# A four-part decoder kernel: raw rows in the mixers' norms, a gather of two fp16 parts, two weight slots over early-dying buffers

## The chip, the core and the metric

The kernel runs on one core of a Trainium2 chip, as one launch. The metric is the device time in microseconds, median of the runs. The engines are named as in the profile: PE (TensorE, matmuls and transposes), DVE (VectorE), ACT (ScalarE), POOL (GpSimd), SP (SyncE, which only asks for loads here). All weights come from HBM in fp32, once each, about 150 MB.

## What is computed

256 tokens of width 1024 pass two layers. Cut to what matters here:

```
h = x
for layer in (0, 1):
    h = h + mixer[layer](rms_norm(h, mix_norm[layer]))      # 0: mLSTM + attention, 1: sparse attention
    h = h + hier_moe(rms_norm(h, ffn_norm[layer]))          # 16 experts, 2 per token
return rms_norm(h, final_norm)

rms_norm(x, g) = x * rsqrt(mean(x * x) + eps) * g           # rstd, one factor per token
mixer: z = x_normed @ w_in; ... rotary, attention ...; y @ w_out
hier_moe: out += combine[:, e] * ((silu(x @ w1[e]) * (x @ w3[e])) @ w2[e])
```

The factor rstd is one number per token, so it can be put on the rows before a product or on its result.

## The kernel before

Every engine runs an instruction list of its own, written out by hand; the order within it is the order of the code, and semaphores join them. PE's products write the eight banks of PSUM. A planner (`Jobs`) hands out banks in turn and remembers who must have emptied a bank. `Z0_ORDER` and `Z1_ORDER` set PE's order in the two mixers: `("z", i)` is the i-th projection of 256 columns, in fp32.

**Loads.** SP asks for 1 MB at a time into a ring of 12 slots (`plan_load`), 17 in the MoE parts, where four pieces of `arena` and `xT` serve as well (`SPARE`). A slot is asked for when what lay in it has been used (`released`); SP's list is in order, so a load that must wait holds up those behind it. Before the change the spare slots come last in the first round, since they hold data of the mixer until its output projection is done (`"mixed"`) or until the router's logits are (`"part"`).

**Norms.** Before a mixer (n = 0, 2) `norm(n)` goes: ACT squares and sums a tile of 128 tokens, POOL makes rstd of it, DVE and ACT scale the rows into `hs`, PE transposes `hs`, DVE and ACT move the transposed rows to `xT` and apply the gain. Before an MoE part (n = 1, 3) PE transposes the raw rows of `h`; rstd enters at the logits and, per expert slot, in `slot_rstds`, `silu` and `gated`.

**MoE.** The router picks two of 16 experts for each token. DVE works out the choice in some 25 small steps; meanwhile PE runs a few idle matmuls. `build_picks` makes a 0/1 matrix, and `gather(g)` multiplies the rows of h by it: four gathers in a layer, one for two pairs of experts each. So that a product with 0 or 1 returns fp32 exactly, h is split into three bf16 parts (`h_part`: the high halves of h, of the rest, and what is left), made by `rest` and `last` on DVE. Then for each of 8 pairs: `hidden_half` twice (w1, w3), `turn_hidden`, `down_half` twice (w2). The results of six pairs are stored to DRAM (`y_rows`) and gathered back by token with four indirect DMAs from POOL (`collect`); those of the last two are added by matmuls (`scatter_pair`). The adds to h end the layer (`h_updated`), and before the change SP asks for layer 1's first weights only after the rows have been gathered.

## Time and profile before

| | us |
|---|---|
| median of 3 runs (572.58 to 575.36) | 574.72 |
| the profiled execution, own time | 575.91 |
| its span | 574.1 |
| PE busy (share of the span) | 553.4 (96%) |
| DVE, ACT, POOL busy | 173.5, 129.7, 60.4 |
| mean DMA rate | 276 GB/s |

The span is the time from the first to the last instruction. The busy time of PE is modelled, since matmuls overlap. The mean clock granted to PE is 0.986 of full speed. The span falls into: mixer 0 to about 153 us, routing to 163, experts to 281, boundary to 287.6, mixer 1 to 438, routing to 448, experts to 565, final norm.

### The profile page before, as it was taken

What the parts mean: (1) busy time and instruction counts of PE and PEld (TensorE: products, weight loads), DVE (VectorE), ACT (ScalarE), POOL (GpSimd) and SP (SyncE); (2) the same over time, 40 slices, a digit from 0 to 9 for tenths busy, and PEclk for the clock granted to TensorE, in tenths of its full rate; (3) what the DMA queues carried; (4) which work ended last, traced back from release to release, by engine and by line L of the source; (5) the groups of instructions that cost most, each with busy time, mean ns of one, the idle gap of its engine ahead of it and who ended that gap; (6) DMA issues with size and microseconds to landing.
All of it is one profiled execution on the core that took longest, in us unless ns stands there. A gap on an engine that the chain in (4) does not pass through costs nothing.

```text
span 574.1 us, 7195 instructions
## 1 busy us (share of the span) xinstructions
PE 553.4 (96%) x2855; PEld 349.7 (61%) x2855; DVE 173.5 (30%) x474; ACT 129.7 (23%) x303; POOL 60.4 (11%) x99
## 2 busy tenths in 40 slices
PE   7999999999989999999799999999999899999994
PEld 4788888884554453533387788888645553535331
DVE  2242243220573111210512143436106721202024
ACT  4272221340210111121310201356202101021212
POOL 2100033210100000002101110045101000000020
PEclk9999999999999999999999997999999999999997
DMA  9997954343499999995799999320045999999952
GB/s 283 353 348 162 385 201 160 129 139 127 161 360 324 412 408 404 406 412 206 251 348 348 348 391 367 121 100 0 2 146 183 356 359 411 409 407 406 409 209 75
DMA packets 75088, 158.29 MB, mean 276 GB/s; under 512 B 11196, under 2 KB 44716, under 8 KB 74924
## 3 DMA queue, kind: packets, MB, share of 16 engines
q1 hardware_dynamic: 72108, 147.30, 71.4%
q10 hardware_dynamic: 1728, 6.29, 2.7%
q0 software_dynamic: 1216, 4.20, 2.2%
q8 instruction: 25, 0.41, 0.3%
q14 instruction: 11, 0.09, 0.1%
HBM read 150.43 MB, written 7.35 MB: 275 GB/s over the span
## 4 chain that ended last, share of the span: by engine, by line
PE 83%; DMA 6%; SPq 5%; DVE 2%; ACT 1%; issue 1%; POOL 1%; POOLq 0%; DVEq 0%; ACTq 0%
PE psum L451 71%; PE psum L1809 8%; SPq L527 5%; DMA ring<-in_w_in_dram 3%; PE psum L455 3%; DMA ring<-y_rows,slot_row 1%; DMA y_rows<-arena 1%; PE psum L1934 1%; ACT hs L773 1%; POOL ring L743 1%; ACT xT L799 0%; DVE h L1547 0%; SPq L499 0%; DVE arena L1334 0%; SPq L494 0%
## 5 line engine op out<-in xcount | busy, mean ns | idle before, releaser
L451 PE MATMUL psum<-ring,arena 128*64 128x512 f32 (+2 forms) x832 | 197.3, 562 | 0.0
L451 PEld LDWEIGHTS psum<-ring,arena 128*64 128x64 f32 (+2 forms) x832 | 70.1, 141 | 108.0 <-issue 104.2
L451 PE MATMUL psum<-xT,ring 128*128 128x256 f32 x512 | 114.7, 385 | 1.9 <-DMA ring<-in_w_in_dram 1.9
L451 PEld LDWEIGHTS psum<-xT,ring 128*128 128x128 f32 x512 | 97.9, 193 | 17.5 <-DMA ring<-in_w_in_dram 2.2
L451 PE MATMUL psum<-arena 128*64 128x512 f32 (+5 forms) x404 | 86.6, 432 | 0.9 <-ACT arena L950 0.9
L451 PEld LDWEIGHTS psum<-arena 128*128 128x128 f32 (+2 forms) x404 | 49.7, 172 | 24.4 <-issue 19.6
L451 PE MATMUL psum<-ring,xT 128*128 128x256 f32 x256 | 56.7, 380 | 0.0
L799 ACT ACTIVATE arena<-psum 128x512 f32<-128x512 f32 (+6 forms) x54 | 24.4, 470 | 126.3 <-PE psum L451 125.7
L451 PEld LDWEIGHTS psum<-ring,xT 128*128 128x128 f32 x256 | 48.3, 190 | 6.8 <-issue 0.3
L1362 DVE SCALAR_TENSOR_TENSOR arena<-psum,arena 128x256 f32<-128x256 f32 x16 | 7.8, 485 | 145.8 <-ACT arena L937 145.8
L963 ACT ACTIVATE arena<-psum 128x512 f32<-128x512 f32 x32 | 18.9, 598 | 80.5 <-PE psum L451 68.6
L1809 PE MATMUL psum<-arena 128*128 128x256 bf16 x256 | 36.4, 273 | 0.0
L1104 DVE TENSOR_TENSOR hs<-arena,const 64x512 f32<-64x512 f32 x20 | 19.6, 978 | 40.1 <-ACT arena L799 39.9
L743 POOL DMA_INDIRECT ring<-y_rows,slot_row x8 | 7.9, 982 | 218.4 <-DMA y_rows<-arena 216.6
L1809 PEld LDWEIGHTS psum<-arena 128*128 128x128 bf16 x256 | 30.1, 144 | 0.0
L681 POOL TENSOR_TENSOR hs<-arena,const 128x512 f32<-128x512 f32 x10 | 13.4, 1340 | 135.6 <-ACT arena L799 135.6
L1358 DVE TENSOR_TENSOR arena<-psum,norm_gain 128x512 f32<-128x512 f32 x32 | 21.6, 690 | 19.3 <-PE psum L1809 19.3
L1809 PE MATMUL psum<-arena,h 128*128 128x256 bf16 x128 | 22.7, 276 | 2.2 <-DVE arena L1334 2.2
L773 ACT ACTIVATE hs<-h 128x1024 f32<-128x1024 f32 x10 | 10.5, 1055 | 57.7 <-DVE h L1228 49.0
L455 PEld LDWEIGHTS psum<-const,arena 128*128 128x128 f32 (+2 forms) x128 | 13.6, 135 | 15.8 <-issue 12.8
L721 POOL TENSOR_SCALAR arena<-arena 128x128 f32<-128x128 f32 (+1 forms) x40 | 19.0, 488 | 32.4 <-DVE arena L1130 32.3
L1228 DVE TENSOR_TENSOR h<-psum,h 128x512 f32<-128x512 f32 x8 | 5.5, 690 | 53.3 <-PE psum L451 53.3
(185 smaller groups left out, 376.2 us busy)
## 6 DMA issues: line engine op xcount, KB each, us to landing
ring<-in_moe_w_dram SPq DMA_DIRECT2D x104, 512.0 KB, 11.1
ring<-in_w_in_dram SPq DMA_DIRECT2D x24, 1024.0 KB, 11.9
ring<-in_moe_w_dram SPq DMA_DIRECT2D x20, 1024.0 KB, 11.6
arena<-in_moe_w_dram SPq DMA_DIRECT2D x20, 512.0 KB, 12.0
arena<-in_moe_w_dram SPq DMA_DIRECT2D x10, 1024.0 KB, 17.3
ring<-in_w_out_dram SPq DMA_DIRECT2D x8, 1024.0 KB, 12.1
y_rows<-arena ACTq DMA_DIRECT2D x12, 512.0 KB, 6.8
ring<-in_nsa_cmp_k_dram SPq DMA_DIRECT2D x4, 1024.0 KB, 12.0
```

Source lines behind the costliest of these rows:

```text
L451: return nc.tensor.matmul(o, lhsT, rhs, start=first, stop=last)
L455: return nc.tensor.transpose(o, i, ident[0:n, 0:n])
L527: sp.dma_start(dst, src).then_inc(slot_loaded[loads[name]["slot"]], 16)
L681: nc.gpsimd.tensor_tensor(cosd[i % 2].rearrange("p (a b) -> p a b", a=2), raw, c, ALU.mult)\
L721: ins = nc.gpsimd.tensor_scalar(p[:, a:b], p[:, a:b], arec[:, u % NPROB, t:t + 1], 1.0 if gate is None else gate[t], ALU.mult, ALU.mult)
L743: nc.gpsimd.indirect_dma_start(place(("y", layer, c))[:, t * D:(t + 1) * D], None, y_dram[layer][:, :], bass.IndirectOffsetOnAxis(ap=slot_ ...
L773: nc.scalar.activation(hs[:, tile, :], src, ACT.Square, scale=D ** -0.5, accum_out=ssq[:, n, tile:tile + 1]).then_inc(sq_done, 1)
L799: emptied(nc.scalar.activation(dst, b if src is None else src(b), ACT.Copy), name)
L963: nc.scalar.activation(y_sb[:, half * BANK:(half + 1) * BANK], bank_ap(half), ACT.Copy)\
L1104: ins = V.tensor_tensor(sn[dst].rearrange("p (a b) -> p a b", a=2), raw[src], s, ALU.mult)
L1358: V.tensor_tensor(xg[:, 2 * j:2 * j + 2, :], bank_ap(4 + j).rearrange("p (k s) -> p k s", k=2), gain, ALU.mult).then_inc(xg_ready, 1)
L1809: ins = nc.tensor.matmul(bank_ap(4 + k // 2)[:, (k % 2) * SG:(k % 2 + 1) * SG], h_part[i][:, t, k:D:KD], pick[:, t, :], start=i == 0 and t ...
```

## The change

It has three parts.

1. In the mixers' norms PE transposes the raw rows of `h`; no engine scales rows first. rstd is applied behind the projections: by ACT's scale where tokens lie on partitions (V, output gate, gates), and where tokens lie along columns by a row of rstd that PE makes with two matmuls of an all-ones matrix and a diagonal (`rstd_rows`). DVE multiplies with that row (`times_rstd`), and the rotary tables are scaled by it on POOL (`scale_tables`). The first loads are put in another order: constants first, the tap columns and gate weights only after the first projection's weights have landed.
2. The rows for the gather are scaled by rstd times 2^10 and split into two fp16 parts: the high one is written by POOL (tile 0) and ACT (tile 1), the low one by DVE (`low`). The gain takes the factor 2^-10. `slot_rstds`, `split_rstd` and `sum_rstd` fall away. The loop for overfull experts is changed alike.
3. The buffers that die early in the mixers (`qkT`, `rope_raw`, `q_raw`, `kk_raw`) now lie where two spare slots are, and those two come first in the MoE plan, as soon as the scores or rotations that read them are done (`raw_a`, `raw_b`). After layer 0's last expert load SP asks at once for the first two projections of layer 1 (`N_EARLY`), before the y rows are gathered; z3 of layer 1 moves ahead of the compression. The final gain is loaded into a ring slot at the end.

```diff
+UP = 2.0 ** 10
...
+        LATE_A, LATE_B = ARENA - 2 * SLOT, ARENA - SLOT
+        qkT = view(8 * T, (8, T), at=LATE_A)
+        rope_raw = view(8 * T, (8, T), at=LATE_B)
...
-        hs_rest = view(TT * D, (TT, D))
-        hs_last = view(TT * D // 2).bitcast(bf16).rearrange("p (t d) -> p t d", t=TT)
-        h_part = [h.bitcast(bf16)[:, :, 1::2], hs_rest.bitcast(bf16)[:, :, 1::2], hs_last]
+        pick = view(TT * SG // 2).bitcast(f16).rearrange("p (t s) -> p t s", t=TT)
+        h_part = [view(TT * D // 2).bitcast(f16).rearrange("p (t d) -> p t d", t=TT) for _ in range(2)]
...
-        q_raw = view(NH * T, (NH, T))
-        kk_raw = view(4 * T, (4, T))
+        q_raw = view(NH * T, (NH, T), at=LATE_A)
+        kk_raw = view(4 * T, (4, T), at=LATE_B)
...
-        N_BEFORE_CMP = 3
+        N_BEFORE_CMP, N_EARLY = 4, 2
...
-            for s in SPARE:
-                last_load[s] = ("part" if s == SPARE[-1] else "mixed", layer)
-            free_slots.extend(SPARE)
+            for s, kind in zip(SPARE, ("mixed", "mixed", "raw_a", "raw_b", "part")):
+                last_load[s] = (kind, layer)
+            free_slots[:] = SPARE[2:4] + free_slots + SPARE[0:2] + SPARE[4:]
...
-        Z1_ORDER = [("z", 0), ("z", 1), ("z", 2), ("cmp1", 0), ("cmp1", 1), ("fold", 0), ("fold", 1), ("z", 3),
-                    ("kcmp",), ("vcmp",), ("z", 4), ("z", 5), ("z", 6), ("cS",), ("gp", 1), ("z", 7), ("gate1",),
+        Z1_ORDER = [("z", 0), ("row", 1), ("z", 1), ("z", 2), ("z", 3), ("cmp1", 0), ("cmp1", 1), ("fold", 0),
+                    ("fold", 1), ("z", 4), ("kcmp",), ("vcmp",), ("z", 5), ("z", 6), ("cS",), ("gp", 1), ("z", 7), ("gate1",),
...
+                if kind == "raw_a":
+                    return jobs.at["cS" if layer else ("mS", MH - 1)]["filled"]
+                if kind == "raw_b":
+                    return rope_ready, 10 if layer else 4
...
+                if layer == 0:
+                    for i in range(N_EARLY):
+                        load_z(1, i)
...
+                    sp.wait_ge(slot_loaded[loads["z", 0, 0]["slot"]], loads["z", 0, 0]["loaded"])
+                    for dst, src in ((cols_raw[0:32, :], A["mlstm_conv_0"].rearrange("j (c p) -> (j c) p", p=P)),
+                                     (cols_raw[32:96, :], A["nsa_cmp_pos_1"].rearrange("a l d -> (a l) d"))):
+                        sp.dma_start(dst, src).then_inc(params_loaded, 16)
+                if i == 1:
...
+                    if n in (1, 3):
+                        pool.wait_ge(rstd_ready, 2 * n + b)
+                        nc.gpsimd.tensor_scalar(rstd_up[:, a:b], rstd[:, n, a:b], UP, 1.0, ALU.mult, ALU.mult)\
+                            .then_inc(rstd_up_ready, 1)
+                        if a == 0:
+                            pool.wait_ge(rstd_up_ready, n)
+                            nc.gpsimd.tensor_scalar(h_part[0][:, 0, :], h[:, 0, :], rstd_up[:, 0:1], 1.0,
+                                                    ALU.mult, ALU.mult).then_inc(high_ready[0], 1)
+                    if n in (0, 2):
+                        pool.wait_ge(rstd_ready, 2 * n + b)
+                        nc.gpsimd.tensor_scalar(hs[:, a, 0:P], ident, rstd[:, n, a:b], 1.0, ALU.mult, ALU.mult)\
+                            .then_inc(diag_ready, 1)
...
+            def scale_tables(layer):
+                pool.wait_ge(row_set, layer + 1)
+                nc.gpsimd.tensor_tensor(cos_r, C("cos"), rstd_row, ALU.mult).then_inc(rope_scaled, 1)
+                nc.gpsimd.tensor_tensor(sin_r, C("sin"), rstd_row, ALU.mult).then_inc(rope_scaled, 1)
+                pool.wait_ge(rope_scaled, 2 * (layer + 1))
...
+                act.wait_ge(rstd_up_ready, n + 1)
+                nc.scalar.activation(h_part[0][:, 1, :], h[:, 1, :], ACT.Copy, scale=rstd_up[:, 1:2])\
+                    .then_inc(high_ready[1], 1)
...
-            def rest(layer, t):
-                vec.wait_ge(h_updated, 8 * layer + 2 * t + 2)
-                V.tensor_tensor(hs_rest[:, t, :], h[:, t, :], h_part[0][:, t, :], ALU.subtract).then_inc(rest_ready, 1)
-
-            def last(layer, t, cols):
-                vec.wait_ge(rest_ready, 2 * layer + t + 1)
-                V.tensor_tensor(hs_last[:, t, cols], hs_rest[:, t, cols], h_part[1][:, t, cols], ALU.subtract)\
-                    .then_inc(last_ready, 1)
+            def low(layer, t):
+                vec.wait_ge(high_ready[t], layer + 1)
+                V.scalar_tensor_tensor(out=h_part[1][:, t, :], in0=h[:, t, :], scalar=rstd_up[:, t:t + 1],
+                                       in1=h_part[0][:, t, :], op0=ALU.mult, op1=ALU.subtract).then_inc(low_ready, 1)
...
-                last(layer, 0, slice(BANK, D))
...
+            def times_rstd(b):
+                b = b.rearrange("p (a t) -> p a t", a=2)
+                return V.tensor_tensor(b, b, rstd_row.unsqueeze(1).to_broadcast([P, 2, T]), ALU.mult)
...
+                times_rstd(wait_filled(vec, ("z", 0, i))).then_inc(z_scaled, 1)
+                if i == 0:
+                    b = wait_filled(vec, ("gp", 0))
+                    emptied(V.tensor_tensor(gate_part, b[:, 0:T], rstd_row, ALU.mult), ("gp", 0))
...
-                    if i == 1:
-                        rest(layer, 0)
-                    if i == 2:
-                        last(layer, 0, slice(0, BANK))
...
-                last(layer, 1, slice(0, D))
-                split_rstd()
+                low(layer, 1)
                 emptied(V.tensor_reduce(cf[0:1, 0:1], b[0:1, 2 * EXPERTS:3 * EXPERTS], AX, ALU.max), ("pos", layer))
+                vec.wait_ge(gain_scaled, 2)
...
-                pe.wait_ge(hsV_ready, n + 1)
+                wait_h(pe, n, 0)
                 for j in range(4):
                     b = open_bank(pe, ("x", n, j))
                     for k in (2 * j, 2 * j + 1):
-                        flip(b[:, (k - 2 * j) * T:(k - 2 * j) * T + P], hs[:, 0, k:D:KD])
-                pe.wait_ge(hsA_ready, n // 2 + 1)
-                pe.wait_ge(hsV_ready, n + 2)
+                        flip(b[:, (k - 2 * j) * T:(k - 2 * j) * T + P], h[:, 0, k:D:KD])
+                wait_h(pe, n, 1)
                 for j in range(4):
                     b = bank(("x", n, j))
                     for k in (2 * j, 2 * j + 1):
                         a = (k - 2 * j) * T + P
-                        ins = flip(b[:, a:a + P], hs[:, 1, k:D:KD])
+                        ins = flip(b[:, a:a + P], h[:, 1, k:D:KD])
                     fill(ins, ("x", n, j))
+
+            def rstd_rows(layer):
+                if layer == 0:
+                    pe.wait_ge(ones_set, 3)
+                b = open_bank(pe, ("row", layer))
+                for t in range(TT):
+                    pe.wait_ge(diag_ready, TT * layer + t + 1)
+                    ins = mm(b[:, t * P:(t + 1) * P], all_ones, hs[:, t, 0:P])
+                fill(ins, ("row", layer))
...
-                                                   start=i == 0 and t == 0 and k % 2 == 0, stop=i == 2 and t == TT - 1,
+                                                   start=i == 0 and t == 0 and k % 2 == 0, stop=i == 1 and t == TT - 1,
                                                    skip_group_check=True)
                         return ins
 
                     if g == 0:
+                        for t in range(TT):
+                            pe.wait_ge(high_ready[t], layer + 1)
                         for k in range(KD):
                             part(0, k)
-                        pe.wait_ge(rest_ready, 2 * (layer + 1))
-                        for k in range(KD):
-                            part(1, k)
-                        pe.wait_ge(last_ready, 3 * (layer + 1))
+                        pe.wait_ge(low_ready, 2 * (layer + 1))
                     for k in range(KD):
-                        for i in (2,) if g == 0 else range(3):
+                        for i in (1,) if g == 0 else range(2):
...
-                pe.wait_ge(rparts_ready, layer + 1)
-                slot_rstds(bank_ap(1)[:, 0:3 * GROUP_PAIRS], range(0, SG, S2)).then_inc(first_rstd, 1)
```

On PE the program begins so before; `norm(0)` transposes `hs`:

```order
L451 MATMUL psum<-xT 128x512 [waits warm_zeroed]
L451 MATMUL psum<-xT 128x512 x3
L455 MATMUL psum<-const,hs 128x128 [waits hsV_ready,first_loaded]
L455 MATMUL psum<-const,hs 128x128 x7
L455 MATMUL psum<-const,hs 128x128 [waits hsV_ready,hsA_ready]
L455 MATMUL psum<-const,hs 128x128 x7
L455 MATMUL psum<-const,cols_raw 128x96 [waits params_loaded]
L451 MATMUL psum<-xT,ring 128x256 [waits bank_emptied0,slot_loaded0]
```

and so after:

```order
L460 MATMUL psum<-xT 128x512 [waits warm_zeroed]
L460 MATMUL psum<-xT 128x512 x2
L464 MATMUL psum<-const,h 128x128 [waits x_loaded0,first_loaded]
L464 MATMUL psum<-const,h 128x128 x7
L464 MATMUL psum<-const,h 128x128 [waits x_loaded1]
L464 MATMUL psum<-const,h 128x128 x7
L460 MATMUL psum<-xT,ring 128x256 [waits bank_emptied0,slot_loaded0]
```

The transposes wait for the rows of x themselves, and the tap columns' transpose (`cols_raw`) is no longer ahead of z0.

On DVE, from the last adds of the output projection of layer 0 to the logits (L1250 before, L1309 after), before:

```order
L1228 TENSOR_TENSOR h<-psum,h 128x512 [waits bank_filled6]
L1228 TENSOR_TENSOR h<-psum,h 128x512 [waits bank_filled7]
L1059 TENSOR_TENSOR arena<-h 128x1024 [waits h_updated]
L1228 TENSOR_TENSOR h<-psum,h 128x512 [waits bank_filled0]
L1063 TENSOR_TENSOR arena<-arena 128x512 [waits rest_ready]
L1228 TENSOR_TENSOR h<-psum,h 128x512 [waits bank_filled1]
L1063 TENSOR_TENSOR arena<-arena 128x512 [waits rest_ready]
L1072 COPY xT<-psum 128x4x128 [waits bank_filled4]
L1072 COPY xT<-psum 128x4x128 [waits bank_filled5]
L1059 TENSOR_TENSOR arena<-h 128x1024 [waits h_updated]
L1250 SCALAR_TENSOR_TENSOR arena<-psum,rstd,router_b 128x20 [waits small_loaded,rstd_ready,bank_filled0]
```

and after:

```order
L1291 TENSOR_TENSOR h<-psum,h 128x512 [waits bank_filled7]
L1291 TENSOR_TENSOR h<-psum,h 128x512 [waits bank_filled0]
L1291 TENSOR_TENSOR h<-psum,h 128x512 [waits bank_filled1]
L1291 TENSOR_TENSOR h<-psum,h 128x512 [waits bank_filled2]
L1125 COPY xT<-psum 128x4x128 [waits bank_filled5]
L1125 COPY xT<-psum 128x4x128 [waits bank_filled6]
L1117 SCALAR_TENSOR_TENSOR arena<-h,rstd_up,arena 128x1024 [waits high_ready0]
L1309 SCALAR_TENSOR_TENSOR arena<-psum,rstd,router_b 128x20 [waits small_loaded,rstd_ready,bank_filled1]
```

The subtractions between the adds are gone; one operation on 1024 columns stands ahead of the logits, and it waits for POOL's high part.

On SP, from the last expert loads of layer 0 on, before:

```order
L527 DMA ring<-in_moe_w1_0_dram 128x1024 [waits hid_half]
L527 DMA ring<-in_moe_w3_0_dram 128x1024
L527 DMA arena<-in_moe_w2_0_dram 128x2x1024 [waits hid_half]
L527 DMA arena<-in_moe_w2_0_dram 128x2x1024 [waits hid_filled]
L578 TENSOR_LOAD count_i0 [waits count_ready]
```

and after:

```order
L540 DMA ring<-in_moe_w1_0_dram 128x1024 [waits hid_half]
L540 DMA ring<-in_moe_w3_0_dram 128x1024
L540 DMA ring<-in_moe_w2_0_dram 128x2x1024 [waits hid_half]
L540 DMA ring<-in_moe_w2_0_dram 128x2x1024 [waits hid_filled]
L540 DMA ring<-in_w_in_1_dram 128x8x256 [waits y_filled] x2
L594 TENSOR_LOAD count_i0 [waits count_ready]
```

The two loads of `w_in` of layer 1 now come ahead of the count, and so ahead of the wait for the gathered rows.

## Rows read from the trace of the kernel before

**Rows 1.** The page's first part: busy us, share of the span, instructions

```profile
PE 553.4 (96%) x2855; PEld 349.7 (61%) x2855; DVE 173.5 (30%) x474; ACT 129.7 (23%) x303; POOL 60.4 (11%) x99
```

**Rows 2.** Chain of waits: start us, us, what; timeline: start us, us, group

```profile
3.75 7.36 DMA ring<-in_w_in_dram
...
5.46 1.06 ACT L773 ACTIVATE hs<-h 128x1024 f32<-128x1024 f32 x1 [0.32 <-DMA h<-in_x_dram]
...
11.15 7.17 PE L451 MATMUL psum<-xT,ring 128*128 128x256 f32 x32 [1.12 <-DMA ring<-in_w_in_dram]
```

**Rows 3.** Timeline of layer 0's mixer: a rotation on DVE, scores on PE

```profile
94.06 0.83 DVE L1111 TENSOR_TENSOR arena<-hs 128x512 f32<-128x512 f32 x1
...
104.83 1.47 PE L451 MATMUL psum<-arena 128*128 128x128 f32 x8
```

**Rows 4.** Chain of waits through the first MoE part: up-projection, gather, up-projection

```profile
179.63 3.66 PE psum L451 x20
183.29 5.48 PE psum L1809 x48
188.77 7.02 PE psum L451 x32
```

**Rows 5.** Timeline of the routing in layer 0: POOL and DVE

```profile
152.54 0.55 POOL L670 TENSOR_TENSOR rstd<-rstd,const 128x1 f32<-128x1 f32 x1
...
156.44 1.21 DVE L1059 TENSOR_TENSOR arena<-h 128x1024 f32<-128x1024 f32 x1
...
156.66 1.40 POOL L670 TENSOR_TENSOR rstd<-rstd,const 128x1 f32<-128x1 f32 x1
...
158.15 0.38 DVE L1250 SCALAR_TENSOR_TENSOR arena<-psum,rstd,router_b 128x20 f32<-128x20 f32 x2 [0.50 <-PE psum L451]
```

**Rows 6.** Groups by shape on POOL: count, busy us, mean ns, idle before

```profile
L721 POOL TENSOR_SCALAR arena<-arena 128x256 f32<-128x256 f32 x20 | 10.8, 538 | 0.0
L721 POOL TENSOR_SCALAR arena<-arena 128x128 f32<-128x128 f32 x20 | 8.8, 438 | 32.4 <-DVE arena L1130 32.3
L701 POOL TENSOR_TENSOR arena<-arena,const 128x8 f32<-128x8 f32 x1 | 2.1, 2096 | 0.1
```

**Rows 7.** Window (busy, clock, DMA share, GB/s), last w1/w3 loads, scatter

```profile
188.80:210.60 21.80, 21.80 (x105) 7.18 (x105) 1.93 (x4) 3.64 (x7) 0.00 (x0) 1.00 1.02 412
...
243.10 1.23 SPq L527 DMA_DIRECT2D ring<-in_moe_w_dram  x1
ring<-in_moe_w_dram SPq DMA_DIRECT2D x1, 512.0 KB, 16.8
...
526.62 1.20 SPq L527 DMA_DIRECT2D ring<-in_moe_w_dram  x1
ring<-in_moe_w_dram SPq DMA_DIRECT2D x1, 512.0 KB, 16.4
...
269.22 3.70 PE L1934 MATMUL psum<-arena,head_gain 128*128 128x512 f32 x8
```

**Rows 8.** Timeline and one window of the boundary between the layers

```profile
271.12 0.94 POOL L743 DMA_INDIRECT ring<-y_rows,slot_row  x1 [0.31 <-issue]
...
278.22 1.28 DVE L1441 SCALAR_TENSOR_TENSOR hs<-ring,arena,hs 128x1024 f32<-128x1024 f32 x1
...
279.61 2.48 DVE L1478 TENSOR_TENSOR h<-psum,hs 128x512 f32<-128x512 f32 x4
...
284.46 3.35 PE L455 MATMUL psum<-const,hs 128*128 128x128 f32 x16 [3.56 <-DVE hs L1078]
...
287.61 21.37 PE L451 MATMUL psum<-xT,ring 128*128 128x256 f32 x96
...
280.90:287.60 6.70, 3.14 (x17) 2.77 (x17) 3.50 (x7) 3.46 (x7) 2.17 (x6) 0.81 1.10 360
```

**Rows 9.** Timeline and one window of layer 1's mixer

```profile
318.14 7.17 PE L451 MATMUL psum<-xT,ring 128*128 128x256 f32 x32 [0.81 <-DMA ring<-in_w_in_dram]
...
349.90:356.60 6.70, 6.70 (x34) 4.84 (x34) 3.87 (x10) 2.07 (x3) 0.00 (x0) 0.50 1.03 409
```

More of the change, by code:

```diff
@@ L101, in hybrid_kernel @@
         norm_gain = sb("norm_gain", [P, 4, KD])
-        final_gain = sb("final_gain", [P, D])
+        scales = sb("scales", [P, D])
+        rstd_row, cos_r, sin_r = [scales[:, i * T:(i + 1) * T] for i in range(3)]
+        all_ones = scales[:, 3 * T:3 * T + P]
         head_gain = sb("head_gain", [P, MH * DH])
@@ L336, in plan_moe_loads @@
                 plan_load(("y", layer, c), 0)
-            more = [s for s in range(NSLOT) if s not in [loads["y", layer, c]["slot"] for c in range(2)]]
+            taken = [loads["y", layer, c]["slot"] for c in range(2)] + free_slots[0:N_EARLY]
+            more = [s for s in range(NSLOT) if s not in taken]
             return more[:6]
@@ L521, in wait_used @@
             def wait_used(eng, name):
-                if loads[name]["before"] is not None:
-                    eng.wait_ge(*released(loads[name]["before"]))
+                before = loads[name]["before"]
+                if before is not None:
+                    if before == ("raw_a", 1):
+                        eng.wait_ge(rope_ready, 8)
+                    eng.wait_ge(*released(before))
             def load(name, dst, src):
@@ L636, in _ @@
             load_moe(1)
+            wait_used(sp, ("gain", 1))
+            load(("gain", 1), place(("gain", 1))[:, 0:D], A["final_norm"].partition_broadcast(P))
             ov = out[0].rearrange("(t p) d -> p t d", p=P)
@@ L1005, in copy_v @@
             def copy_v(i):
-                copy_out(v_sw[:, i].rearrange("p t n -> p (t n)"), ("z", 1, 8 + i))
+                b = wait_filled(act, ("z", 1, 8 + i))
+                for t in range(TT):
+                    ins = nc.scalar.activation(v_sw[:, i, t], b[:, t * 256:(t + 1) * 256], ACT.Copy, scale=rstd[:, 2, t:t + 1])
+                emptied(ins, ("z", 1, 8 + i))
             copy_raw(0)
+            copy_raw(1)
+            act.wait_ge(rstd_ready, 2 * 2 + 2)
             for kv in range(2):
@@ L1024, in _ @@
             b = wait_filled(act, "gate1")
-            emptied(nc.scalar.activation(gates.rearrange("p t h c -> p (t h c)"), b[:, 0:TT * 3 * NH], ACT.Sigmoid),
-                    "gate1")
+            for t in range(TT):
+                ins = nc.scalar.activation(gates[:, t].rearrange("p h c -> p (h c)"), b[:, t * 3 * NH:(t + 1) * 3 * NH],
+                                           ACT.Sigmoid, scale=rstd[:, 2, t:t + 1])
+            emptied(ins, "gate1")
             copy_v(0)
@@ L1543, in _ @@
             moe(1)
+            gain = loads["gain", 1]
+            vec.wait_ge(slot_loaded[gain["slot"]], gain["loaded"])
+            final_gain = place(("gain", 1))
             for i in range(4):
```

225 lines of the change are left out of this document (109 added, 116 removed).

## The prediction

> **What bounds the kernel now.** I read the page first: TensorE (PE) is busy for 553.4 of 574.1 us [rows 1]. Its busy time is modelled, so this says only that PE is almost never seen to wait. The chain of waits then names PE's matmuls for over four fifths of the span, and its pieces in order of time say where it is something else: the load of the first weights, the routing of tokens in each mixture-of-experts (MoE) part, and the boundary between the layers. So anything taken off PE's queue, and any stall in those three places, should count in full, unless the next thing behind it is late. That next thing is the DMA queue: through an MoE part it moves 412 GB/s at a share of 1.02 while PE works without a gap [rows 7]. The timeline of the places concerned gave the rest. The reader is to see three kinds of row: a matmul group with its time, an idle time in brackets with its releaser, and the landing of a load.
>
> The sum is made against the profiled execution's own time, 575.91 us (span 574.1, and 1.8 around it). That is 1.2 us over the median of the runs, 574.72.
>
> **Start of the kernel.** Before, z0 of layer 0 begins at 11.15 us, when its weights have landed: issued at 3.75, 7.36 us on the way [rows 2]. The x path was free slightly earlier. The change puts nothing but the constants, x and one gain ahead of that load, and holds the other loads back until it has landed. It is then issued about 1 us earlier, and its 1 MB no longer shares the DMA engines with gates, columns and z1. At about 400 GB/s behind 1.1 MB of x and constants I take a landing at 8.5 and a first matmul at 8.8. PE can't be earlier by much: the second tile of x arrives at 5.46 [rows 2], and 16 transposes, two evacuations and the four warm-up matmuls less one follow. Gain 2.3 us, bounds 1.0 and 3.0. Against it stands the held-back queue: the gate bias, which lay behind z0's load and ahead of z1's, is now issued after z1 at some 11 us, lands by my reckoning at 16 to 18 (two small loads behind 1 MB), and the gate matmuls want it at 16.4, behind z0. I take 0.3 us of stall, bounds 0 and 1.7. Net 2.0.
>
> **Work added to PE.** In each mixer two matmuls with an all-ones matrix turn rstd into a row. Eight records of mixed 128 and 256 columns take 1.47 us [rows 3]; four of 128 are some 0.5. Two layers and one transpose of the tap columns that used to lie in front of z0: 1.0 us on the path. What is added beside it: VectorE (DVE) multiplies six projections by that row (0.62 us each, as an add of that width [rows 8]), GpSimd (POOL) scales two tables, ScalarE (ACT) copies V in two pieces. In the mixers PE runs gapless while DVE is mostly idle, so I price this at nothing; were the cover gone, it would be 0.62 us for each projection. Two moved waits are the same: the expert loads now stand behind a wait for the fourth rotation of layer 0, which ends at 94.06 + 0.83 [rows 3]. Fourteen slots of 1.05 MB at 412 GB/s need 36 us from there, so they would be in by 131; the experts start behind the first gather, after 163.
>
> **The gather and the slot scales.** A gather is 48 records in 5.48 us, 0.114 us each [rows 4]. Two parts in place of three leave 32 records, 3.65 us: 1.83 us off each of four gathers, 7.3 us a layer. fp16 has no row; I take bf16's rate. At fp32's rate for the same columns the 32 would take as long as 64, which the bound below allows for. The small matmuls on rstd parts sit inside pieces such as the 20 records in 3.66 us [rows 4] where 16 at 7.02 us for 32 make 3.51; with the one behind the first gather I take 0.6 us a layer. Together 7.9 us a layer, and all of it lies on PE's queue.
>
> **Routing.** PE waits here for DVE, so the order on DVE decides. Of the five subtractions before, three went ahead of the logits; now one does, a 128x1024 with two SBUF inputs like the 1.21 us one [rows 5]. It sits where that one sat. The row beside it shows a price: POOL's pow took 1.40 us while DVE ran it, and 0.55 for the other tile, and the logits followed at 158.15 [rows 5]. The new one starts perhaps 0.1 later and is 0.07 longer, so I take 0.2 us a layer. POOL now also writes the high part of tile 0, 128x1024. The nearest rows are two widths of its tensor_scalar, 438 ns for 128 and 538 for 256 columns [rows 6]: extended, 1.1 us; four times the 256 would be 2.2. It may take until 156.39, when POOL's next scale is due; from 153.4 (152.54 + 0.55 and a small scale) that is 3.0 us. So nothing is added, up to 3 us.
> The Trainium skill's "SBUF — State Buffer", section "Who interferes with whom", has a DVE instruction with two SBUF inputs and a GpSimd one that reads SBUF exclude each other in full, and leaves alone a DVE add that reads PSUM and SBUF. By that rule, the trace agrees: 1.40 against 0.55. It also speaks for no delay of the residual adds that run beside the new POOL operation; without it I would add up to 1.0 us a layer.
>
> **Do the weights keep up?** A pair of experts needs 6.3 MB and one stored half megabyte, 16.6 us at 412 GB/s, while PE takes 13.7 us a pair before (7.02 up, 3.9 turn and down, half a gather of 5.48) and 12.8 after. PE lives from 17 preloaded slots and loses ground with each pair, so the last pair is the test. Its last w1/w3 load was issued at 243.10 and took 16.8 us: 259.9 [rows 7]. PE wants it at 265.7, half an expert pair's up-projection (3.5 us, [rows 4]) ahead of the scatter at 269.22 [rows 7]: a slack of 5.8. In layer 1 the same load lands at 526.62 + 16.4 = 543.0, for a use at about 550.4: slack 7.4. After the change PE is 7.7 us earlier there. The loads that are limited by slots move with the first released slot, 2 us earlier, and one store of y moves ahead of them (1.3 us). Land 259.2, wanted 258.0: 1.2 us late in layer 0, 0 in layer 1. Bounds 0 and 3 in each. I take 0.5 in all. The two slots over early-dying buffers let 14 loads in place of 12 be done before the routing; that fills the gap at the start of the MoE part, but it frees no slot sooner, so I count no gain.
> MoE 0: 7.9 - 0.2 - 0.5 = 7.2. MoE 1: 7.9 - 0.2 = 7.7.
>
> **Boundary between the layers.** Before: last add of h ends at 282.09 (279.61 + 2.48), then square, pow, scaling, transposes, and z0 starts at 287.61 [rows 8]; PE's clock was granted at 0.81 over that stretch [rows 8], so its transposes ran partly at the lower level. Now PE transposes raw rows: tile 0 from 280.85 (two of the four adds), about where its scatter ends, tile 1 from 282.09; with an evacuation of two pieces z0 starts at 283.5. Gain 4.1, bounds 3.3 and 4.5. Against it: two 1 MB loads of layer 1's weights are now asked for ahead of the gathered y rows. The last of the four row gathers was asked for at 271.12 on an empty queue, and DVE took it at 278.22 [rows 8]. Now the rows start 7.5 us earlier, when the last expert weights and those two loads are still on their way: 6.0 MB in all, 14.6 us from 259.6, so they end between 270.3 (an even share) and 274.3 (last of all) where 270.5 is wanted. I take 1.5 us, bounds 0 and 4. Net 2.6.
> "DMA: Bandwidth & Descriptors", section "Queues, rings and completion order", of the Trainium skill has each DMA engine take turns between queues, packet by packet. By that rule the even share holds and this term would be 0; no row shows the three queues at once.
>
> **Layer 1's weights.** After the boundary z3 was the twelfth load and PE waited for it at 318.14, 0.81 us [rows 9], after about 0.5 for the compression weights. With two loads done beforehand and z3 ahead of the compression, the next projection's load is the eleventh in 37 us, wanted after 42. Gain 1.3, bounds 0.8 and 1.5.
>
> **Sum.** 2.0 - 1.0 + 7.2 + 2.6 + 1.3 + 7.7 = 19.8. 575.9 - 19.8 = 556.1 on the profiled execution's scale, 554.9 beside the median of the runs. The clock was at half for 349.9 to 356.6 [rows 9], after matmuls of 15 columns; those stay, so I leave it, with 3.3 us to gain if it doesn't fall.
>
> **Rivals.**
> (a) The DMA takes the gain back: the last loads do not move at all, and both layers wait for them. Stall 3.5 in layer 0, 1.5 in layer 1, and the y rows 4 us late: 554.9 + 4.5 + 2.5 = 561.9. For it: the share of 1.02. Against: the slack of 5.8 and 7.4 us. With only the first half it is 559.
> (b) The start and the norms give nothing, because other waits stand right behind (weights for z0, y rows): 554.9 + 2.0 + 2.6 = 559.5. For it: z0 already waited for its load, not for x. Against: PE idle of 3.56 us with DVE's scaling named as releaser [rows 8].
> (c) Slower: POOL's 128x1024 operation to fp16. No row has that form, and POOL's time doesn't follow size alone: a pow on 8 elements took 2.1 us [rows 6]. It stands in order ahead of tile 1's rstd, so from 3.0 us on each further microsecond delays the logits, in both layers. The 19.8 us are used up when it takes 13 us; at 14 the time is 577. Against: 0.78 ns a column in the rows above.
> (d) The clock also stays at the full level in layer 1: 551.6.
>
> **Chances.** Forecast with its own bounds (551 to 558.5) 0.68; (a) and (b) together 0.18; (d) 0.08; (c) 0.03; 0.03 for no change that can be told, which would need several terms to fail. A measurement of this kernel tells 0.5% (2.9 us) from no change. So faster 0.94, within 0.5% 0.03, slower 0.03. The range is 549.5 to 562: from all good bounds with (d) to (a).
>
> **What would show it.** First matmul on ring weights at about 8.8 us, with the gate matmuls not over 1 us late. Gathers of 32 records in 3.65 us; 3.8 us or more means fp16 isn't bf16's equal. Logits within 0.3 us of the same distance from the last residual add; if later, POOL's operation shows over 3 us. PE's idle before the last pair attributed to a ring load: (a). Distance from the last scatter of layer 0 to z0 of layer 1: 6.7 us before, 2.6 to 4.1 expected. No wait for weights at layer 1's fifth projection. The prediction is wrong if the MoE part shrinks by under 5 us, or if PE shows a new idle of over 2 us anywhere.

## The result and the profile after

The changed kernel took 559.03 us (median of 4 runs, 557.87 to 560.95), the kernel before 574.98 in the same series (572.58 to 575.36): a ratio of 0.9735, 95% interval 0.9696 to 0.9773. A later series of six gave 559.94 and 0.9759 (0.9729 to 0.9790). The forecast was 554.9 us with a range of 549.5 to 562.0: the direction and most of the gain came, some 4 us did not, and the result lies just outside the bounds of the forecast's own sum (551 to 558.5). The profiled execution took 559.18 us, its span is 557.4; before it was 575.91 and 574.1 [rows 1].

The page of the changed kernel, its first two parts (busy us and share; granted clock by slices):
```profile
span 557.4 us, 6911 instructions
PE 538.8 (97%) x2701; PEld 334.4 (60%) x2701; DVE 171.1 (31%) x457; ACT 130.9 (23%) x311; POOL 67.4 (12%) x116
PEclk9999999999989999999999997999999999999998
```
PE is as full as before with 154 matmuls less, so the bound has stayed where it was, for nearly all of the span. The 8 in the twelfth slice (153 to 167 us) stands in layer 0's routing and was not there before.

Cutting both traces at the same six instructions shows where the 16.7 us came from. Each number is the distance between the starts of two groups of matmuls, in us:

| stage | before | after | change | forecast |
|---|---|---|---|---|
| start to z0 of layer 0 | 11.15 | 9.87 | -1.3 | -2.3 |
| z0 to first gather | 152.07 | 152.91 | +0.8 | +1.0 |
| first gather to scatter, layer 0 | 106.00 | 101.02 | -5.0 | -7.4 |
| scatter to z0 of layer 1 | 18.39 | 15.60 | -2.8 | -2.6 |
| z0 to first gather, layer 1 | 160.27 | 159.45 | -0.8 | -0.6 |
| first gather to scatter, layer 1 | 106.00 | 98.41 | -7.6 | -7.9 |
| scatter to the end | 20.22 | 20.14 | -0.1 | 0 |

Two stages miss: the start by 1.0 and layer 0's MoE part by 2.4. Layer 1's MoE part, the same code, came as forecast; that is the first thing to explain. The timeline of the changed kernel, PE alone (start us, us, group, idle before and its releaser):
```profile
156.92 3.68 PE L460 MATMUL psum<-const 128*128 128x512 f32 x8
161.18 0.28 PE L460 MATMUL psum<-arena,counters 128*128 128x16 bf16 x5 [0.58 <-DVE arena L1377]
162.78 5.37 PE L1869 MATMUL psum<-arena 128*128 128x256 f16 x32 [1.32 <-DVE arena L1393]
...
438.85 3.74 PE L1869 MATMUL psum<-arena 128*128 128x256 f16 x32 [1.32 <-DVE arena L1393]
```
The first gather of layer 0 took 5.37 us, the one of layer 1 3.74, for the same 32 records. The windows say why (stretch and its length, busy us and count of PE, PEld, DVE, ACT and POOL, then granted clock, DMA share, GB/s):
```profile
163.80:167.20 3.40, 3.40 (x18) 2.72 (x17) 0.69 (x1) 0.00 (x0) 0.00 (x0) 0.50 0.59 235
182.00:258.00 76.00, 76.00 (x400) 31.83 (x398) 12.94 (x24) 12.34 (x26) 0.00 (x0) 1.00 1.02 407
341.40:348.00 6.60, 6.60 (x29) 4.45 (x30) 4.78 (x12) 2.07 (x3) 0.00 (x0) 0.50 0.46 161
```
From 163.8 to 167.2 the granted clock was 0.50, the lower level of 1.2 GHz, behind two idle times and five 16-column matmuls. At half clock 3.4 us do the work of 1.7. The lost 1.7 us are the larger part of the 2.4. Some 0.3 more are missing in layer 1 too (7.6 of 7.9), where PE waited for nothing: the gathers and small matmuls are worth that much less than forecast. The third is one wait, in the last pair of experts:
```profile
250.64 8.80 PE L460 MATMUL psum<-ring,arena 128*64 128x512 f32 x40
260.21 3.65 PE L460 MATMUL psum<-ring,arena 128*64 128x512 f32 x16 [0.77 <-DMA ring<-in_moe_w_dram]
263.80 3.70 PE L1978 MATMUL psum<-arena,head_gain 128*128 128x512 f32 x8
```
The second half of the last up-projection waits 0.77 us for its weights, of which the forecast had charged 0.5: the slack of 5.8 us is gone. The whole MoE part before it ran at a DMA share of 1.02 and 407 GB/s.

The boundary, by the chain of waits (start us, us, what):
```profile
253.25 7.31 DMA y_rows<-arena
265.34 8.56 DMA ring<-y_rows,slot_row
273.93 1.30 DVE hs L1480
275.31 1.30 DVE h L1517 x2
276.66 1.16 PE psum L464 x8
279.40 2.61 PE psum L460 x11
```
DVE's four adds of h take 2.48 us and end at 277.79:
```profile
275.31 2.48 DVE L1517 TENSOR_TENSOR h<-psum,hs 128x512 f32<-128x512 f32 x4
```
PE's transposes now follow the adds of h at once, and z0 starts 1.6 us after h is whole, where it took 5.5 before [rows 8]. But the chain in front of it is no longer PE's: it is the last y store and the last row gather, with 8.56 us from request to landing.

The start, the same view:
```profile
2.58 7.24 DMA ring<-in_w_in_dram
9.87 7.17 PE psum L460 x32
```
z0's load was asked for 1.2 us earlier and was under way as long as before, 7.24 against 7.36 [rows 2], though nothing was queued behind it.

### The profile page after: what moved, and what is told of

Same layout as the page of the kernel before. It is cut to its first block, busy times and chain, and to the rows that moved or that the text cites. A ratio compares the mean times of both kernels' runs of the same rounds, so it can differ in the third digit from the quotient of the medians.

```text
span 557.4 us, 6911 instructions
## 1 busy us (share of the span) xinstructions
PE 538.8 (97%) x2701; PEld 334.4 (60%) x2701; DVE 171.1 (31%) x457; ACT 130.9 (23%) x311; POOL 67.4 (12%) x116
## 4 chain that ended last, share of the span: by engine, by line
PE 89%; DMA 4%; DVE 3%; ACT 1%; issue 1%; POOL 1%; SPq 0%; POOLq 0%; DVEq 0%; ACTq 0%
PE psum L460 79%; PE psum L1869 6%; PE psum L464 3%; DMA ring<-y_rows,slot_row 2%; DMA y_rows<-arena 1%; PE psum L1978 1%; DMA ring<-in_w_in_dram 1%; ACT hs L820 1%; POOL ring L789 1%; ACT xT L847 0%; DVE h L1593 0%; DVE h L1517 0%; DVE arena L1393 0%; DVE hs L1480 0%; DVE xT L1136 0%
## 5 line engine op out<-in xcount | busy, mean ns | idle before, releaser
L460 PE MATMUL psum<-arena 128*64 128x512 f32 (+5 forms) x404 | 92.8, 430 | 0.0
L460 PEld LDWEIGHTS psum<-arena 128*128 128x128 f32 (+2 forms) x404 | 51.2, 170 | 24.4 <-issue 20.5
L1421 DVE TENSOR_TENSOR arena<-psum,arena 128x256 f32<-128x256 f32 x16 | 6.8, 425 | 147.0 <-ACT arena L992 147.0
L847 ACT ACTIVATE arena<-psum 128x256 f32<-128x256 f32 (+6 forms) x47 | 20.6, 456 | 97.1 <-PE psum L460 96.9
L1869 PE MATMUL psum<-arena 128*128 128x256 f16 x256 | 31.7, 284 | 2.6 <-DVE arena L1393 2.6
L1869 PEld LDWEIGHTS psum<-arena 128*128 128x128 f16 x256 | 29.2, 146 | 8.3 <-issue 7.6
L1162 DVE TENSOR_TENSOR hs<-arena,scales 64x512 f32<-64x512 f32 x20 | 21.4, 1071 | 37.9 <-ACT arena L847 37.6
L722 POOL TENSOR_TENSOR hs<-arena,scales 128x512 f32<-128x512 f32 x10 | 13.2, 1319 | 118.3 <-ACT arena L847 118.3
L992 ACT ACTIVATE arena<-psum 128x256 f32<-128x256 f32 x16 | 6.2, 386 | 64.2 <-PE psum L460 64.2
```

Of the source, the lines that this page charges most:

```text
L460: return nc.tensor.matmul(o, lhsT, rhs, start=first, stop=last)
L722: nc.gpsimd.tensor_tensor(cosd[i % 2].rearrange("p (a b) -> p a b", a=2), raw, c, ALU.mult)\
L847: emptied(nc.scalar.activation(dst, b if src is None else src(b), ACT.Copy), name)
L1162: ins = V.tensor_tensor(sn[dst].rearrange("p (a b) -> p a b", a=2), raw[src], s, ALU.mult)
L1421: return V.tensor_tensor(hdn, bank_ap(bank)[:, HID:2 * HID], silu_t, ALU.mult)
L1869: ins = nc.tensor.matmul(bank_ap(4 + k // 2)[:, (k % 2) * SG:(k % 2 + 1) * SG], h_part[i][:, t, k:D:KD], pick[:, t, :], start=i == 0 and t ...
```

## Experiments

Two theories for the missing part. **Clock:** the granted clock falls in the first gather, behind idle time that has become longer (0.58 + 1.32 us against 0.51 + 1.10). **Queue:** the shorter gathers have brought PE's demand up to what the DMA queue can deliver, so that weights and y rows come late; this is rival (a) of the prediction. The changed kernel was run once more as the level:

> The changed kernel once more, as the level for the others of this job: 559 us, with the clock at half during the first gather of layer 0 (5.37 us for its 32 records, 3.74 in layer 1) and a wait of 0.8 us for the weights of the last expert pair in layer 0. If the slow gather is an accident of one execution, it is 3.7 us here and the time about 557.4.

It took 559.94 us (557.84 to 561.25, six runs). The profile: first gather 5.38 us in layer 0 and 5.38 in layer 1, and no fall at all near 341. So the falls wander: each costs 1.7 us (or twice that), and which places are hit differs from execution to execution. Its waits (us in total, times, longest):
```profile
PE psum L460 <- DMA ring<-in_moe_w_dram: 2.5, 2, 1.5
PE psum L464 <- DVE h L1517: 1.7, 1, 1.7
```
Both layers wait for the last pair's weights here, 1.0 and 1.5 us. The execution shown above was the lucky one in layer 1. In its chain, the load that decides:
```profile
516.60 18.24 DMA ring<-in_moe_w_dram
534.84 0.14 issue
534.98 3.65 PE psum L460 x16
```

**Dummy matmuls around the position matmuls (warm).**
```
+ mm(bank(("x", n, 0))[:, 0:256], ident, const[:, 0:256])
  pe.wait_ge(sel_ready, layer + 1)
  ...
+ for _ in range(2):
+     mm(bank(("x", n, 1))[:, 0:256], ident, const[:, 0:256])
```


> One more dummy matmul pass of 256 columns ahead of the position matmuls and two behind them, in both layers, so that TensorE hardly idles before the first gather. Theory (clock): the first gather of layer 0 is slow because the granted clock fell to half behind the idle time before it; here it runs at full clock in 3.7 us instead of 5.4, everything behind it is 1.7 us earlier, and the time falls from 559.0 to 557.3 (557 to 558). Rival 1 (operands): the gather waits inside for the second low part, which VectorE writes until 163.6; then it stays at 5.4 us and the time at 559. Rival 2 (weights): the gather gets fast, but the weights of the last pair in layer 0 come when they come; the wait there grows from 0.8 to some 2.4 us, and the time stays at 559.

558.38 us, ratio 0.9735 (0.9709 to 0.9761), 1.6 us under the level of its series, though the two intervals overlap. Timeline of PE:
```profile
163.41 1.11 PE L460 MATMUL psum<-const 128*128 128x256 f32 x4
164.96 3.74 PE L1872 MATMUL psum<-arena 128*128 128x256 f16 x32 [0.44 <-DVE arena L1393]
```
The gather runs at full clock, in 3.74 us in layer 0 and 3.73 in layer 1; the wait for operands (rival 1) is excluded. Rival 2 holds in part: layer 0's last pair waits 1.20 us for its weights, against 0.77 and 1.00 without the dummy matmuls, so some of what the gather gives goes there. Over all profiles of the changed kernel and its variants that lack these matmuls, the clock fell in 8 of 14 first gathers; with them in 0 of 8. In this execution it fell from about 11 us instead, in layer 0's z0, and near 342, so the span (557.8) shows no gain by itself. The mean granted clock of the six runs was 0.9912 against 0.9885, and 0.0027 of 558 us is the 1.5 us gained: all of the gain is clock.

**One or none of layer 1's loads ahead of the y rows (early1, early0).**
```
- N_BEFORE_CMP, N_EARLY = 4, 2
+ N_BEFORE_CMP, N_EARLY = 4, 0      # early1: 4, 1
```


> Only one of layer 1's weight loads stands ahead of the y rows instead of two. Theory (shared queue): the two loads slow the last y store and the four row gathers by 1.5 to 2.2 us together, of which 1.1 us reaches the path; with one, half of it comes back (0.5 us), while the second load is issued behind the rows, at about 275, lands near 283.5 and is wanted near 282.3: a stall of some 1.2. Sum +0.6, 559.6 us (558.5 to 560.5). Rival (the rows cost what they cost): rows as late as now, and the stall alone, 560.2 or more.

> None of layer 1's weight loads stands ahead of the y rows. Theory (shared queue): store and row gathers take 6.7 and 6.9 us again instead of 7.3 and 8.6, and h is ready 1.1 us earlier; but z0's weights, issued behind the rows near 274.4, land about 9.3 us later as in the kernel before, near 283.7, and z0 wants them at 278.3: a stall of some 5.4. Sum +4.3, 563.3 us (562 to 565). Rival (the rows are not touched by the loads): h as late as now, the time 564.4 or more.

560.24 and 559.58 us, neither to be told from 559.94. My forecast for early0 was wrong by 4 us, in the time of the request: z0's load was asked for as soon as the last row had landed, at 270.45, and was there for z0 at 276.99 without a wait. Scatter to z0 was 14.82 us with one load in front of the rows and 14.02 with none. With both it was 15.60 and 16.18, and 15.39 and 14.63 in warm and in no_hold (below). So taking both loads away shortens the boundary by 0.6 to 2.2 us; for taking one away no gain is shown, as 14.82 lies among the four values with both. The cost later is small: at full clock, layer 1 from z0 to gather was 156.4 us in early0, against 156.0 and 156.2. What hides the gain in the medians is in part the clock, whose mean was 0.9868 in early0's six runs against 0.9885, some 0.9 us. Timeline of early0, DVE's second row add of the last tile and z0:
```profile
270.46 1.28 DVE L1480 SCALAR_TENSOR_TENSOR hs<-ring,arena,hs 128x1024 f32<-128x1024 f32 x1
276.99 3.26 PE L460 MATMUL psum<-xT,ring 128*128 128x256 f32 x14 [0.39 <-DVE xT L1136]
```

**Fewer bytes (light), and the same cut in the kernel before (before_light).**
```
- load(name, *w2_parts(layer, 2 * p + i, place(name)))
+ dst, src = w2_parts(layer, 2 * p + i, place(name))
+ half = slice(0, 1 if 2 <= p < 6 else 2)
+ load(name, dst[:, :, half, :], src[:, :, half, :])
```


> Leaves out half of the second-layer expert weights of pairs 2 to 5 in both layers (4.2 MB less a layer; the slots keep older data). Theory (DMA bound): with the shorter gathers the last pair's weights are late by 0.8 to 1.8 us in a layer, since the queue runs without a pause at 412 GB/s from the first slot released and is some 89 us behind it; with 10 us of transfers less the waits vanish in both layers, first gather to scatter is 98.4 us at full clock instead of 99.7 to 100, and the time falls by 2.3 us to 557.4. Rival (release): the last loads wait for their slots, not for the queue; then the waits stay at 2.3 us in sum and the time at 559.7.

> The kernel before with half of the second-layer expert weights of pairs 2 to 5 left out in both layers, the same cut as in light. Theory: before the change PE never waited for expert weights in the executions read, so the cut gives nothing in the stages (first gather to scatter stays 106.0 us), and the boundary stays at 18.4 or, in executions in which the queue was just behind, a little shorter: 574 us, 0 to 1 below the kernel before. Rival: 4.2 MB less a layer gives 2 us or more here too (contention of transfers and engines, not late weights); then light's gain says nothing about the change.

light leaves out weights and doesn't compute the function any more; only its time is of use. It took 555.75 us (552.06 to 557.22, four runs), ratio 0.9692 (0.9651 to 0.9734); its profiled execution, the fastest of the four, has the clock at full level until the tail, and a span of 550.3. No line of its waits names an expert load, so the last loads had waited for the queue and not for their slots. PE at the boundary:
```profile
269.54 3.71 PE L1980 MATMUL psum<-arena 128*128 128x512 f32 x8
273.09 2.11 PE L464 MATMUL psum<-const,h 128*128 128x128 f32 x16
275.58 1.75 PE L460 MATMUL psum<-xT,ring 128*128 128x256 f32 x7 [0.39 <-DVE xT L1138]
```
First gather to scatter is 98.42 and 98.40 us, and scatter to z0 14.02, with both early loads still in front of the rows. PE's transposes follow the scatter without a gap: here the queue isn't behind, and the rows cost nothing in spite of the early loads. Other executions of the changed kernel, with 1.7 us taken off for each fall of the clock, need 99.2 to 100.4 for the MoE part, except the 98.41 above. The kernel before with the same cut: 573.27 against 574.03 us, ratio 0.9982 (0.9969 to 0.9994), first gather to scatter 106.00 and 105.99. So the cut is worth 0.8 us there (0.3 to 1.8) and some 3.5 in the changed kernel (555.75 against 559.2, the middle of ten runs). Those ten are of other series than light; by the ratios it is 2.5 to 3.8. The profiled executions, with 1.7 us taken off for each fall, say the same: waits and late rows together are 2.5 us in the first one and 5.0 in after_again. The queue became a bound by the change. The rival (contention as such) would have had to shorten the MoE part of the kernel before, and it stayed at 106.0.

**The third part put back as dead work (third_part).**
```
+ def again(k):
+     if k % 2 == 0:
+         for a in (k, k + 1):
+             for t in range(TT):
+                 nc.tensor.matmul(..., h_part[0][:, t, a:D:KD], pick[:, t, :], start=t == 0 and a == k, ...)
```


> The changed kernel with 16 matmuls more in each gather, of the size of those it saved (results overwritten, so they cost time only). Theory: the eight gathers give back 8 x 1.83 = 14.6 us, but the 2.3 us that the last pairs wait for weights go at the same time: +12.3, 572 us. So of the 15 us gained all but some 2 would be the gather's. If the weights don't bound (PE's sum alone counts), +14.6, 574.3 us. If the loads had taken a good part of the gain from the gather (the rival of the prediction), +10 or less.

568.77 us, ratio 0.9900 (0.9865 to 0.9935). I had expected 572. The chain through one gather:
```profile
184.84 0.60 PE psum L1879 x4
185.43 0.88 PE psum L1869 x8
186.32 0.45 PE psum L1879 x4
186.76 0.89 PE psum L1869 x8
187.65 0.45 PE psum L1879 x4
188.09 0.88 PE psum L1869 x8
188.98 0.44 PE psum L1879 x4
189.42 0.89 PE psum L1869 x8
190.31 7.02 PE psum L460 x32
```
48 records from 184.84 to 190.31, 5.47 us, against 3.70 for 32: 1.77 each, 14.2 for eight gathers. Its span, 567.9, less 3.4 for two falls of the clock is 564.5, 14.2 over light's 550.3. Of that only 9.5 us show against the changed kernel's 559.2. Taken by itself this lies where I had put the third case (+10 or less). Its runs had a higher mean clock, 0.9916 against 0.9885, worth 1.7 us; with that taken out it is 11.2. The other 3 us are waits for weights and rows that vanish when PE slows down, as light has it (3.5). I had counted 2.3 for the weights and forgotten the rows (scatter to z0 is 14.02 us here too). Put the other way: the gather saves 14.2 us of PE, and the queue keeps a fifth to a quarter of it.

**Loads not held back at the start (no_hold).**
```
- sp.wait_ge(slot_loaded[loads["z", 0, 0]["slot"]], loads["z", 0, 0]["loaded"])
```


> The loads behind z0's are issued at once instead of after its landing. Theory of the prediction (shared engines): z0's load then shares with gate, columns and z1, lands 1 to 2 us later, 560.5 to 561.5. Rival (own time): its 1 MB took 7.2 to 7.7 us with nothing behind it and 7.36 before with loads behind it, so it lands near 10 as now, the other loads come sooner, and the time is 559.7, unchanged.

561.05 us (556.09 to 561.35, four runs), ratio 0.9747 (0.9697 to 0.9798); not to be told from the changed kernel. The timeline:
```profile
2.58 0.67 SPq L540 DMA_DIRECT2D ring<-in_w_in_dram  x1
3.29 0.83 SPq L629 DMA_DIRECT2D cols_raw<-in_mlstm_conv_dram  x1
10.38 2.86 PE L460 MATMUL psum<-xT,ring 128*128 128x256 f32 x12 [2.52 <-DMA ring<-in_w_in_dram]
```
z0 starts at 10.38 with the others asked for at once; with the hold it was 9.65 to 10.38 in nine profiles, 10.1 on the mean. So about 0.3 us of the start, if any, is the holding back; the rest is the earlier request. The median lies where the first theory had put it, but by luck: its load does not land 1 to 2 us later. In this execution the clock fell behind the narrow matmuls of layer 1 and in its first gather.

**Putting together (warm_early0, warm_split_e0, best_halves).** The last two add to warm_early0:
```
- ("z", 6), ("cS",), ("gp", 1), ("z", 7)
+ ("z", 6), ("cS",), ("gp", 1), ("cS2",), ("z", 7)     # cS: tile 0, cS2: tile 1
```
best_halves also loads z0's first megabyte in two halves.


> The dummy matmuls around the position matmuls together with no early loads of layer 1. Each alone: warm took 1.5 us off (559.9 to 558.4); without the early loads, scatter to z0 of layer 1 was 14.0 us against 15.4 to 16.2, with no stall at z0. If they add up: 557.1 us, both gathers at full clock, z0 of layer 1 14.0 us after the first scatter. If the early loads are worth what they cost later in layer 1: 558.4.

> warm_early0 (556.5 us) with the 32 compressed-score matmuls of 15 columns in layer 1 cut in two halves of 16, the gate matmuls (256 columns) between them. Behind the 32 in a row the granted clock fell in nearly every execution read (1.7 to 3.4 us lost in that stage). Theory: with the wide matmuls between, the clock stays full there: 554.8 us, z0 to first gather in layer 1 156.2 instead of 157.9 us. Rival: the clock falls all the same, there or elsewhere: 556.5.

> warm_split_e0 with z0's 1 MB weight load of layer 0 cut in two loads of 0.5 MB, and the first four matmuls started on the first half. Theory: the first half lands at least 0.8 us before the second, the four matmuls are done when the second lands near 10, and z0 ends 0.8 us earlier: 0.8 us below warm_split_e0. Rival: the halves land together, or the second lands later by the cost of one more issue: 0 to 0.5 us slower.

556.51, 555.83 and 555.10 us, ratios 0.9694 (0.9661 to 0.9728), 0.9692 (0.9667 to 0.9718) and 0.9668 (0.9649 to 0.9688). Windows of warm_split_e0:
```profile
150.00:200.00 50.00, 49.29 (x282) 1.00 0.82 308
333.00:350.00 17.00, 17.00 (x109) 1.00 0.35 128
```
The clock was at full level through routing and scores, and in the whole span but its tail; in the eleven profiles with the 32 narrow matmuls (15 columns) in a row it fell behind them in eight, in the two with them in halves in none. z0 to gather in layer 1 is 156.18 us, as expected; the time, 555.8, is 1 us above what I expected and can't be told from warm_early0's. Its waits show what is left: 2.2 us for the last pairs' weights. With the halved first load z0 starts at 9.38 instead of 9.65 and the gather after it at 162.52 instead of 162.57: no gain shown. The last two are 3.4 and 4.1 us below the changed kernel's 559.2, best_halves with an interval that touches none of the changed kernel's.

## Why the prediction was right in part

The measured 559.03 us lies in the range only because the range reached as far as the rivals (a) and (b), which together had a chance of 0.18. By one of its own signs the prediction fails in layer 0: it was to be wrong if the MoE part shrank by under 5 us, and that part shrank by 4.98, and by 4.7 in after_again. Two terms were wrong in their reason (the landing of the first load, one rate for all gathers), one was too small (the weights).

- **Start (forecast -2.3, came -1.3).** The step that failed: a landing at 8.5 "at about 400 GB/s". The load takes 7.0 to 7.8 us from request to landing, alone or with company (no_hold), so only the 1.2 us of the earlier request were to be had. The stall of the gate matmuls (0.3) did not come; the added work and the routing took 0.8 us in the stage behind, where 0.7 had been set for them.
- **Gather (forecast 1.83 each).** Three of four in layer 0 and all of layer 1 took 3.69 to 3.74 us, and eight are worth 14.2 us by third_part, 1.77 each: 48 fp16 records took 5.47 us where 48 bf16 records took 5.48 [rows 4]. The step that failed is the first gather of layer 0: I took one rate for all, while the clock was granted at half there. Over many runs the falls cost the same before and after: the mean granted clock was 0.9885 in eleven runs before and in six after. Before, a fall came at the transposes of the boundary, behind an idle time of 3.56 us [rows 8]; the change closed that gap, and falls came in the first gathers. That the one took the place of the other is my reading, and no run shows it.
- **Weights (forecast 0.5, came 0.9 in the profile: 101.02 less 1.7 for the clock, against light's 98.42).** The mechanism was worked out (landing at 259.2, wanted at 258.0 in layer 0; measured 260.2 and 259.4) and then undersized: "0 in layer 1" and a value of 0.5 for both. In the eight other profiles with 32-record gathers and all bytes both layers wait, 0.6 to 1.8 us each. This is the step of the sum that failed. In layer 1 the deciding load lay 85.9 us behind the first released slot before (457.1 to 543.0) and 89.0 in after_again (445.8 to 534.8), while PE wants it 5.7 us sooner.
- **Boundary (forecast -2.6, came -2.8).** Both terms held: with a free queue the norm is worth 18.39 - 14.02 = 4.4 us (forecast 4.1), and the late rows took 1.6 in the profile (forecast 1.5), 2.2 in after_again. The last row gather took 8.56 us with the two loads in front of it and, with those gone, some 6.1 (264.29 to 270.4 in early0). By the Trainium skill ("DMA: Bandwidth & Descriptors", section "Queues, rings and completion order") each DMA engine takes turns between queues, packet by packet; read as an even share, this would have made the term 0. This case's trace does not bear that out: with the two loads in front of the rows the term was 0 only in light and third_part, where the queue was not behind, and 0.6 to 2.2 us in the four profiles of the others.
- **Layer 1's weights (forecast -1.3).** The wait of 0.81 us for z3 [rows 9] is gone, PE waits for no weights at the fifth projection, and the stage came 0.2 us better than forecast, with a fall of the clock worth 3.4 us in both kernels.
- **Routing (forecast +0.2).** The logits start 0.07 us later than before, counted from the end of the last add of h (3.79 against 3.72), and the first gather another 0.2 behind them. POOL's operation of 128x1024 to fp16, rival (c), took 1.12 us, as extended from the two narrow rows:
```profile
152.75 1.12 POOL L701 TENSOR_SCALAR arena<-h,rstd_up 128x1024 f16<-128x1024 f32 x1
155.71 1.28 DVE L1117 SCALAR_TENSOR_TENSOR arena<-h,rstd_up,arena 128x1024 f16<-128x1024 f32 x1
155.93 1.47 POOL L693 TENSOR_TENSOR rstd<-rstd,const 128x1 f32<-128x1 f32 x1
157.49 0.39 DVE L1309 SCALAR_TENSOR_TENSOR arena<-psum,rstd,router_b 128x20 f32<-128x20 f32 x2 [0.50 <-PE psum L460]
```
The pow on tile 1's rstd, beside DVE's subtraction, took 1.47 us, and the one on tile 0's, alone, 0.55: as before the change.
- **Rivals.** (a) forecast 559 to 561.9. Its mechanism is there, in both layers, but smaller than (a) had it (3.5 and 1.5 us of stall, rows 4 us late): light puts weights and rows together at 3.5 us, and the forecast had charged 2.0 of them (0.5 and 1.5). So it explains some 1.5 of the missing 4.1 us, and that the time came out at (a)'s 559 is in part luck. Against it I had set the slack of 5.8 and 7.4 us at the last load, although the paragraph on the weights had used it up. (b) fell in its second half: the norm gave its 4 us; the start gave 1.3 of its 2.3. (d) occurs: behind the scores of layer 1 the clock stays full in light, in third_part, in after_again and in the last two versions.

In the profiled pair 3.1 us are missing: the start (1.0), the clock in the first gather (1.7), the weights over their 0.5 (0.4) and 0.3 in each MoE part make 3.7, and the other stages came some 0.7 better than forecast. Between the medians it is 4.1, since the sum took off 1.2 us for the profiled execution before, which lay that far above the median then known, while the one after lies 0.15 above its own. What share of the medians' difference each cause has can't be said closer than by light: 3.5 us for weights and rows together, with an interval that overlaps those of the changed kernel. Left open: why the same load lands 87.4 us or less behind the first released slot in one execution and 89 in others.

## What to carry to other kernels

When PE is made faster in a part whose DMA share is already 1.0, work out the slack of the last load and believe the result; a wait that is computed as 1.2 us late isn't to be entered as 0.5. A small cut of the bytes, in the old and in the new kernel, tells in two runs whether transfers have become the bound. And where PE idles for a microsecond or two around tiny matmuls, try wide dummy matmuls there: here they cost nothing that shows (z0 to first gather 152.99 us in warm_early0, 152.91 without), and the first gathers behind them ran at full clock in all eight cases. Last, a fall of the clock in one of two profiles need not be an effect of the change: take the falls off both before comparing stages.

## What was new about the hardware

The falls of the granted clock wander between executions of one kernel, over five places (z0 of layer 0, the two first gathers, the scores of layer 1, and in the kernel before the transposes at the boundary), and each cost 1.7 or 3.4 us of the span; the last 5 us and more, behind PE's last product, were at half clock in every profile and cost nothing. Every place followed either idle time or matmuls of 15 or 16 columns. Idle times of about 0.58 and 1.32 us around five 16-column matmuls were followed by a fall in 8 of 14 cases, 0.51 and 1.10 us in 0 of 4, and, with wide dummy matmuls in them, idle times of up to 0.15 and 0.44 us in 0 of 8. Whether the length of the idle time or the width of the matmuls in it decides is not shown.

A 1 MB load of weights behind 1.1 MB of x and constants took 7.0 to 7.8 us to land whether or not a second 1 MB load was queued behind it.
